# A two-layer transformer block with routed experts: the second layer's expert outputs summed over tokens in PSUM

## The edit

In the second layer the 64 lists are put into 24 sets of 128 slots: four whole lists (one set each), 20 middle lists in ten pairs (64 slots each), and 40 light lists of 32 slots, four to a set, two to a unit. That makes 34 units. The order is `LLPPLPLPLPLPLPLPLPLPWWWW`, L light, P pair, W whole. A set's rows are gathered and turned once, in two halves through one bank. The down products of a set are multiplied by the gate `mod[:, 5]` as they leave PSUM; a matrix SEL (slot against token, with the slot's weight where the slot holds the token) multiplies them on TensorE into four banks that hold the residual stream in token rows from the start. The scatter, the return of the rows and the weighing are gone from this layer, and the last norm's squares, root and scaling work on the four banks in token rows. The first layer's experts are as before.

```diff
-FULL = (24, 8)
+FULL = (24, 4)
+MIDDLE, LIGHT = 20, 40
+LAST_ORDER = 'LLPPLPLPLPLPLPLPLPLPWWWW'
...
+        if kind == 'P':
+            sets.append((FULL[1] + j, [((r, r + MIDDLE // 2), [(0, 64), (64, P)])]))
+        if kind == 'L':
+            n = LIGHT // 4
+            sets.append((FULL[1] + MIDDLE // 2 + j, [((r + 2 * n * g, r + 2 * n * g + n), [(64 * g, 64 * g + 32), (64 * g + 32, 64 * g + 64)])
+                                                     for g in range(2)]))
...
# TensorE
+                def set_up(r, strips, gus):
+                    for k in range(KD):
+                        for m, (a, b) in enumerate(strips):
+                            last = mm(bank[2][a:b].rearrange("p (g n) -> p g n", g=2), xgT[:, r, P * k + a:P * k + b],
+                                      gus[m][:, :, k, :], k == 0, k == KD - 1)
+                    last.then_inc(m_sem(l, 'up_done'), 1)
...
+                def add_set(r, q, last_set):
+                    for i in range(NLAT):
+                        for half in range(2):
+                            last = mm(bank[4 + 2 * i + half][:], SEL[:, q, P * i:P * i + P], yy[:, r, 512 * half:512 * half + 512], False, last_set)
...
+                    for u in range(n_units + 1):
+                        if u < n_units:
...
+                            set_up(n % 2, STRIPS[u], [expert_views(expert_slot(l, first_load[u] + m))[0] for m in range(len(units[u]))])
+                        turns = u + 1 < n_units and begins(u + 1)
+                        if u == 0:
+                            start_sum()
+                        if turns:
+                            turn_of_set(SET_OF[u + 1], 0, u)
...
+                        for n in range(N_SETS):
+                            if LAST_UNIT[n] == u - 2:
+                                accumulate(n)
+                        if u >= 1:
+                            down_of_unit(u - 1, 0)
+                        if turns:
+                            turn_of_set(SET_OF[u + 1], 1, u)
+                        if u >= 1:
+                            down_of_unit(u - 1, 1)
+                        if u < n_units:
...
+                            set_inner_turn(u % 2, unit_rows(u))
...
+                if latent(l):
+                    accumulate(N_SETS - 1)
# VectorE
+                def select(q, tok, w):
+                    dve.tensor_scalar(SEL[:, q, :], TOKENS, tok, w, ALU.is_equal, ALU.mult).then_inc(m_sem(l, 'sel_done'), 1)
+                def gated(n, rows, half):
+                    tt(yy[rows, n, 512 * half:512 * half + 512].rearrange("p (c t) -> p c t", t=SEQ),
+                       bank[1 + 2 * half][rows].rearrange("p (c t) -> p c t", t=SEQ), GATE[rows, 2 * half:2 * half + 2]
+                       ).then_inc(m_sem(l, 'yy_dve'), 1)
...
+                    for i in range(NLAT):
+                        wait('ACT', 'fin.sq', 0, i, 1)
+                        tt(FSS[:, 4 + i:5 + i], FSS[:, 2 * i:2 * i + 1], FSS[:, 2 * i + 1:2 * i + 2], ALU.add).then_inc(*done('DVE', 'fin.ss', 0, i))
+                        wait('ACT', 'fin.root', 0, i)
+                        dve.reciprocal(FRT[:, 2 + i:3 + i], FRT[:, i:i + 1]).then_inc(*done('DVE', 'fin.rstd', 0, i))
+                        wait('DVE', 'fin.rstd', 0, i)
+                        for half in range(2):
+                            stt(HR[:, i, 512 * half:512 * half + 512].rearrange("p (c t) -> p c t", t=SEQ),
+                                bank[4 + 2 * i + half][:].rearrange("p (c t) -> p c t", t=SEQ), FRT[:, 2 + i:3 + i],
+                                GAIN[:, 2 * half:2 * half + 2]).then_inc(*done('DVE', 'fin.rows', 0, i, half))
# GpSimd
+                    for n in range(N_SETS):
...
+                        gather_weights(n)
+                        if n + RING < N_SETS:
+                            pool.wait_ge(m_sem(l, 'xg_turned'), 2 * n + 2)
...
+                            gather_set(n + RING)
```

More of the change, by code:

```diff
@@ L30, with moe_sets, unit_rows, begins @@
 FIXED = 0
-FULL = (24, 8)
+FULL = (24, 4)
+MIDDLE, LIGHT = 20, 40
+LAST_ORDER = 'LLPPLPLPLPLPLPLPLPLPWWWW'
+def moe_sets():
+    first, count, sets = {'W': 0, 'P': FULL[1], 'L': FULL[1] + MIDDLE}, {'W': 0, 'P': 0, 'L': 0}, []
+    for kind in LAST_ORDER:
+        j = count[kind]
+        r = first[kind] + j
+        if kind == 'W':
+            sets.append((j, [((r,), [(0, P)])]))
+        if kind == 'P':
[4 more added lines that the diff above has]
+                                                     for g in range(2)]))
+        count[kind] += 1
+    assert [count[k] for k in 'WPL'] == [FULL[1], MIDDLE // 2, LIGHT // 4]
+    return sets
+SETS = moe_sets()
+N_SETS = len(SETS)
+SET_OF = [q for q, (_, units) in enumerate(SETS) for _ in units]
+STRIPS = [at for _, units in SETS for _, at in units]
+LAST_UNIT = [max(u for u, q in enumerate(SET_OF) if q == n) for n in range(N_SETS)]
+def unit_rows(u):
+    return slice(STRIPS[u][0][0], STRIPS[u][-1][1])
+def begins(u):
+    return u == 0 or SET_OF[u] != SET_OF[u - 1]
 def moe_units(l):
+    if l == DEPTH - 1:
+        return [ranks for _, units in SETS for ranks, _ in units]
     n, full = (NE - FULL[l]) // 2, FULL[l]
@@ L605, in load_modulation @@
                 for k in range(len(LATE) - 4, len(LATE)):
-                    sp.wait_ge(*after('DMA', f'modrow{k % 4}.out', 0, k))
+                    sp.wait_ge(*after('DMA', f'comb{k % 4}.modulation', 0, k))
                 for lw in range(DEPTH):
@@ L610, in load_modulation @@
                     for g in range(2):
-                        sp.dma_start(MODR[lw][g * n:g * n + n], src[g, MOD_FROM[lw]:48]).then_inc(*done('DMA', 'modturn.rows', 0, lw, g, by=16))
-            sp.dma_start(cst[:], io['cst']).then_inc(*done('DMA', 'cst.all', 0, by=16))
+                        sp.dma_start(MODR[lw][g * n:g * n + n], src[g, MOD_FROM[lw]:48]).then_inc(*done('DMA', 'x.modulation', 0, lw, g, by=16))
+            sp.dma_start(cst[:], io['cst'][:, 0:NC]).then_inc(*done('DMA', 'cst.all', 0, by=16))
             for s, name in enumerate(('x', 'ctx')):
@@ L622, in _ @@
             for l in range(DEPTH):
+                if l > 0:
+                    sp.wait_ge(*after('DMA', f'comb{NT - 1}.rows', 0, l - 1))
+                    sp.dma_start(TOKENS, io['cst'][:, NC:NC + SEQ]).then_inc(*done('DMA', 'cst.tokens', 0, by=16))
                 for lw, kind, j, _ in ring_chunks()[l][3 if l == 0 else 0:]:
@@ L625, in _ @@
                         load_modulation()
+                    if (lw, kind, j) == (1, 'out', 0):
+                        sp.wait_ge(*after('DMA', 'x.gate', 0))
+                        sp.wait_ge(*after('ACT', 'norm1.bias', 1, KD - 1))
+                        for n, (dst, src) in enumerate(((GATE, gate_row[0]), (GAIN, io['final_norm_g']))):
+                            sp.dma_start(dst, src.partition_broadcast(P).rearrange("p (c t) -> p c t", t=SEQ)
+                                         ).then_inc(*done('DMA', 'cst.final', 0, n, by=16))
                     load_chunk(lw, kind, j)
@@ L721, in build, with sets_walk @@
                             ('cum+', 'n+', 'rv+', 'rk+', 'qg+', 'kdec+'), ('cum', 'rv', 'rk', 'n', 'qg', 'kdec'))
+        def sets_walk(first, rows, out, inner):
+            n = len(SET_OF)
+            rows(0)
+            for u in range(n + 1):
+                if u < n:
+                    first(u)
+                if u + 1 < n and begins(u + 1):
+                    rows(SET_OF[u + 1])
+                if u >= 1:
+                    out(u - 1)
+                if u < n:
+                    inner(u)
         def first_visit(i, d):
@@ L868, in turn_late @@
             def turn_late(lw):
-                wait('DMA', 'modturn.rows', 0, DEPTH - 1, 1)
+                wait('DMA', 'x.modulation', 0, DEPTH - 1, 1)
                 n, o = 2 * (48 - MOD_FROM[lw]), bank[scan_bank(0, 3, 1, 'sn0')]
@@ L1282, in _ @@
                 n_units = len(units)
[L1284 to L1307, removed]
+                def lists_rest(o):
+                    wait('DVE', 'rt.list', l, CAP // 8 - 1)
+                    for h, q in ((0, 0), (0, 1), (1, 0), (1, 1)):
+                        at, to = HALF * q + 32 * h, HALF * h + 32 * q
+                        last = mm(o[to:to + 32, 0:full], LST[:, at:at + 32], PERM[:, 0:full])
+                    last.then_inc(*done('PE', 'rt.rest', l))
@@ new lines, in set_turn @@
+                def set_turn(r, half):
+                    for c in range(4 * half, 4 * half + 4):
+                        last = tr(bank[0][:, P * (c % 4):P * (c % 4) + P], xg[:, r, c::KD])
+                    last.then_inc(m_sem(l, 'xg_turned'), 1)
+                def set_up(r, strips, gus):
[4 more added lines that the diff above has]
+                    last.then_inc(m_sem(l, 'up_done'), 1)
@@ new lines, in set_inner_turn, with set_down @@
+                def set_inner_turn(r, rows):
+                    for c in range(2):
```

(154 more changed lines are left out.)

315 lines of the change are left out of this document (238 added, 77 removed).

## The program it belongs to

```python
def moe_ffn(x2, w_router, bias, w_gate, w_up, w_down, sw_gate, sw_up, sw_down):
    scores = jax.nn.sigmoid(x2 @ w_router)
    ...                                    # 4 of 8 groups, then 6 of the experts in them: idx
    wts = jnp.take_along_axis(scores, idx, axis=-1)
    wts = wts / jnp.sum(wts, axis=-1, keepdims=True) * ROUTED_SCALE
    ...                                    # each expert's list of tokens, in blocks: t_idx, wb, e
        xb = xpad[t_idx]
        hb = jax.nn.silu(xb @ w_gate[e]) * (xb @ w_up[e])
        yb = (hb @ w_down[e]) * wb[:, None]
        y = y.at[t_idx].add(yb)
    shared = (jax.nn.silu(x2 @ sw_gate) * (x2 @ sw_up)) @ sw_down
    return y[:T] + shared

# in each layer, behind the mixers
f = moe_ffn(rmsnorm(x, norm2_g[l]) * (1.0 + mod[:, 4]) + mod[:, 3], ...)
x = x + mod[:, 5] * f
# behind the last layer
return rmsnorm(x, final_norm_g)
```

## The kernel as it stood

| | |
|---|---|
| kernel, median of three | 2191.88 us |
| the profiled execution's own time | 2188.61 us |
| its span in the profile | 2186.8 us |
| mean granted TensorE clock | 0.979 |
| HBM read / written | 556.58 MB / 51.25 MB |

### Its profile

How to read it: one execution, slowest core, us unless ns; L and a number is a source line. 1 busy time by engine, 2 the same in 40 slices (tenths; PEclk the granted TensorE clock), 3 DMA queues, 4 the chain that set the end, 5 groups by cost and what they waited for, 6 DMA issues and landing times.

```text
span 2186.8 us, 34034 instructions
## 1 busy us (share of the span) xinstructions
PE 2023.6 (93%) x13958; PEld 1138.8 (52%) x13958; DVE 681.2 (31%) x1548; ACT 501.1 (23%) x1141; POOL 276.0 (13%) x323
## 2 busy tenths in 40 slices
PE   6999999999998999999999998999998888899988
PEld 3444567984443444444446566689763333333335
DVE  2031276651651111111114252766361111111113
ACT  3111275442301111111111212734211111111111
POOL 0001111210111111111110000022011111111110
PEclk9999999999999999999999999999999999999999
DMA  9698510001199999999986401100179999999983
GB/s 390 231 305 259 194 10 2 4 4 63 67 380 424 424 423 423 423 416 416 418 367 283 155 12 40 39 3 4 64 295 419 419 410 413 408 417 410 410 336 138
DMA packets 140551, 564.00 MB, mean 258 GB/s; under 512 B 27902, under 2 KB 65355, under 8 KB 90347
## 3 DMA queue, kind: packets, MB, share of 16 engines
q1 hardware_dynamic: 110443, 495.06, 56.1%
q0 software_dynamic: 24192, 38.54, 5.2%
q10 hardware_dynamic: 5760, 28.18, 3.2%
HBM read 556.58 MB, written 51.25 MB: 278 GB/s over the span
## 4 chain that ended last, share of the span: by engine, by line
PE 64%; DMA 23%; DVE 6%; SPq 2%; ACT 2%; issue 2%; ACTq 0%; DVEq 0%; POOLq 0%
PE bank L818 58%; DMA ring<-in_moe_w_up 11%; DMA arena<-in_moe_w_up 8%; PE bank L821 5%; DMA ring<-in_w_ada 2%; DMA ring<-y_rows 1%; DVE arena L1381 1%; SPq L594 1%; ACT arena L2081 1%; DMA arena<-y_rows 1%; DVE h_t L1381 1%; ACT L2081 1%; SPq L582 1%; DVE h_t L1384 1%; DVE arena L1954 0%
## 5 line engine op out<-in xcount | busy, mean ns | idle before, releaser
L818 PE MATMUL bank<-ring,arena 128*64 128x512 f32 (+4 forms) x2688 | 699.8, 509 | 52.1 <-DMA ring<-in_moe_w_up 36.0
L818 PE MATMUL bank<-arena 64*64 64x64 f32 (+6 forms) x5688 | 689.1, 318 | 40.6 <-DMA ring<-in_moe_w_up 14.9
L818 PEld LDWEIGHTS bank<-arena 64*64 64x64 f32 (+4 forms) x5688 | 348.2, 145 | 247.2 <-issue 222.9
L818 PEld LDWEIGHTS bank<-ring,arena 128*64 128x64 f32 (+3 forms) x2688 | 264.9, 149 | 319.2 <-issue 307.2
L2078 ACT ACTIVATE arena<-bank 128x256 f32<-128x256 f32 (+6 forms) x478 | 214.8, 461 | 541.9 <-PE bank L818 366.6
L1381 DVE TENSOR_TENSOR arena<-arena,bank 128x256 f32<-128x256 f32 (+2 forms) x112 | 47.6, 425 | 664.1 <-ACT arena L2081 643.7
L821 PEld LDWEIGHTS bank<-cst,arena 128*128 128x128 f32 (+2 forms) x1214 | 156.7, 176 | 140.0 <-issue 116.3
L821 PE MATMUL bank<-cst,arena 128*128 128x128 f32 (+2 forms) x1214 | 184.6, 288 | 9.5 <-ACT arena L2078 3.9
L818 PE MATMUL bank<-ring,h_t 128*128 128x384 f32 (+5 forms) x704 | 192.2, 429 | 0.0
L2546 POOL DMA_INDIRECT y_rows<-h_t,arena x80 | 79.9, 999 | 834.6 <-DVE h_t L2004 834.6
L2081 ACT ACTIVATE arena<-bank 128x256 f32<-128x256 f32 (+1 forms) x86 | 33.3, 387 | 637.8 <-PE bank L818 637.8
(11 more groups left out here) (192 smaller groups left out, 1317.4 us busy)
## 6 DMA issues: line engine op xcount, KB each, us to landing
ring<-in_moe_w_gate SPq DMA_DIRECT2D x78, 1024.0 KB, 17.2
ring<-in_moe_w_up SPq DMA_DIRECT2D x78, 1024.0 KB, 21.8
ring<-in_moe_w_down SPq DMA_DIRECT2D x78, 1024.0 KB, 17.8
arena<-in_moe_w_gate SPq DMA_DIRECT2D x50, 1024.0 KB, 17.3
arena<-in_moe_w_up SPq DMA_DIRECT2D x50, 1024.0 KB, 21.7
arena<-in_moe_w_down SPq DMA_DIRECT2D x50, 1024.0 KB, 17.1
ring<-in_w_ada SPq DMA_DIRECT2D x52, 576.0 KB, 6.0
ring<-in_w_in SPq DMA_DIRECT2D x12, 1152.0 KB, 11.6
```

The source lines that it names most:

```text
L818: return pe.matmul(o, a, b, start=first, stop=last)
```

## Measured

Run time stayed within half a per cent, up by 0.42%.

The changed kernel took 2203.95 us, the median of seven runs (2198.50 to 2207.18), beside 2194.17 us for the kernel before; the ratio is 1.0042, with a 95% interval of 1.0024 to 1.0060. The forecast was 2169 us. The profiled executions span 2196.7 us and 2186.8 us. One run of the kernel before took 5257.12 us and is in no ratio.

A forecast was written before the change was run, and what follows sets the result against it. Transfers bound the experts at 7.75 us each, then TensorE the four whole lists, ending at 2160 or 2161: 26 us less than before, 3 to 5 given back. Predicted 2169 us, 2153 to 2186 in 8 of 10 cases.

The forecast's parts named there:

- allowance for held-up transfers: Second layer's experts: 3 to 5 us given back for later released slots and the longer start together.
- the pace: Second layer's experts: transfers bound them, at about 7.75 us an expert instead of 7.99, with the scattered rows gone.
- The tail: After the last sum: squares, root, scaling and output write take 6 to 7 us, ending at 2160 or 2161.
- The light units: Light units: two 32-column strips run beside each other; one after the other would cost 10.7 us more in 20 units.
- The fit: Light set plus pair set: 42 us of TensorE's work fit under six experts' transfers, 46.5 us.
- The whole lists: Last four lists: TensorE 15.5 us each against 7.75 of transfer, a new bound; the last starts near 2136.
- The start: Before the second layer's first unit: a longer start, covered with later released slots by 3 to 5 us.
- the end of the last list: Last whole list: it starts near 2136, its products and sum end near 2154.

The follow-up runs named there:

- four variants of it: Changed kernel with whole lists spread over the order, 2168.18 us; three quarters of the sum left out, 2155.70; sum behind the down products, 2166.58; both edits, 2150.77.

## Looking back

### Why the prediction was wrong

The forecast was 2169 us, 25 faster, and the kernel became 10 us slower. The step that failed is the allowance for held-up transfers. The forecast let transfers set the pace at 7.75 us an expert and gave back only 3 to 5 us, for weight slots released later and for a longer start together. The 54 experts up to the last light set took 441.5 us instead of 418.5, 23 us more.

The main cause is where the sum stands. Issued ahead of the down products, it frees the weight slots 3.6 us later in two of three units, and the transfers ran at 388 GB/s. With the sum moved behind the down products and nothing else changed they ran at 420 GB/s, the same experts took 408.2 us, and the kernel took 2166.6 us instead of 2204.0, which is 1.2% faster than before. The place of the four whole lists costs time as well: spread over the order, with the sum where it was, the kernel took 2168.2 us. But the forecast had counted the whole lists at the end, so their place is not where it missed.

Point by point:

- *The tail.* The forecast said that without the scatter, the return of rows and the norm in columns, the end would come 6 to 7 us after the last sum. It came 6.0 us after it, where it had been 52.5 us after the last down product. Right.
- *The light units.* The forecast needed strips of 32 columns to run beside each other. A light unit's up products, 32 records, took 7.06 us, the same as a pair's 7.09 us with strips of 64. Right. The Trainium skill, in "TensorEngine Tiling (Array Packing)", section "Available Configurations", lists four tiles for 128x32; the trace agrees for two of them at a time.
- *The fit.* The forecast set 42 us of TensorE's work for a light set and a pair set against 46.5 us of transfers, and concluded that transfers keep the pace. The work was 43.8 us (15.6, 15.8 and 12.4 for the three units), 1.4 of them up products at the lower clock, so on average it did fit. The average hides the hold-up, which the kernel with the sum behind the down products puts at 33 us (441.5 to 408.2): the first two units take 15.6 and 15.8 us and the pair 12.4, against about 15 us of transfer each, and five slots hold two and a half units. A transfer of down weights that waits for its slot holds up the gate and up weights behind it, in one case 18 us, while a transfer lands in 11 to 14. Then TensorE waits, and starts the next unit late. Whether the same would vanish with the gate and up weights issued ahead of such a down transfer was not tested.
- *The clock*, which the forecast left out. Behind each of the nine waits of 3.5 to 5.2 us, up products took 8.4 to 9.9 us instead of 7.06. In one of these stretches matmuls start every 0.85 us instead of 0.43, the half level of 1.2 GHz beside 2.4 GHz. The Trainium skill, in "TensorE: Matmul & The Clock Gate", section "HAM oscillation — how this bites in real kernels", describes a kernel in which waits for transfers lower the clock for the work behind them; this trace agrees, by the 9.79 us behind a wait of 4.23 us. This cost some 20 us in the changed kernel and as much before, where it was part of the 7.99 us an expert from which the forecast started. With the sum behind the down products it cost 4 us, so of the 35 us between that kernel and the changed one, some 15 are this.
- *The whole lists.* The forecast took 15.5 us each; they took 14.8 to 15.6, and the last started 57.6 us after the last pair, not 62. From its start to the end of the last sum the forecast allowed 18 us. It took 27.0: a sum and the down products of the list before it, 7.2 us, and two short waits for VectorE had been left out.
- *The start.* The first unit started at 1633.0 us instead of 1624.4. Some 5 of the 8.6 us cannot be laid on the change with any safety, since they are no more than the scatter between executions: at one product of TensorE well ahead of the second layer's experts, the kernel before stood at 1198.5 us, the changed one at 1203.6, and the four variants of it, with the same program up to there, at 1198.5 to 1208.1. Some 3 us lie in front of the first unit, where the new turning of the residual stream takes 1.9.

In sum, from the forecast's end at 2160.5: 8.6 us for the start, 23 for the pace, 9 for the end of the last list, 4 less for the whole lists, which gives 2197, the span of the profile. Against before, the tail saved 46 us, the stage ahead of it took 48 us more and started 9 us later.

That the kernel with the sum behind the down products came within 3 us of the forecast is luck in part: its pace was 10 us better than the forecast's over the 54 experts, and its start 11 us later.

What stays open is the size. The 33 us are somewhat more than half of what the 16 sums in this stretch take in all (3.6 us each), and nothing in the forecast's averages gives that number. The two parts, paused transfers and the clock, are measured, but how they feed each other is read from the traces and was not tested alone.

### What to carry to other kernels

Where a ring of buffers is fed by transfers at full rate, compare not only the work per round with the transfer per round, but each unit's work with the time that the ring covers (this half is argued from the traces), and put work that frees a buffer ahead of work that frees none: the same instructions in the other order were worth 37 us here. Uneven units (15 us of work for 7.5 us of transfer) belong between units that wait, not at the end, where nothing hides them. An end that becomes shorter by 46 us is no gain if the stage ahead of it becomes longer by 48.

### What the runs showed of the hardware

- TensorE's clock fell behind waits for weights, and the longer ones cost each time: behind all nine waits of 3.5 to 5.2 us in the changed kernel the up products took 8.4 to 9.9 us instead of 7.06, behind one of 2.03 us 8.76, behind one of 0.84 us 7.09. The kernel before, with 24 waits of 2.4 us on average, lost as much in this way as the changed one with 11 of 4.0 us, some 20 us each (granted clock 0.96 and 0.95 from 1640 to 2100 us). With the sum behind the down products, 17 waits of 1.5 us on average cost 4 us (0.99).
- With the scatter gone and the slots free early, an expert's weights took 7.56 us. The bytes alone (3% fewer than the 7.99 us of before carried) had promised 7.75; the transfers also ran at 420 GB/s instead of 414.
- Executions of the changed kernel and its four variants reached the first unit of this stage 10 us apart (1629.1 to 1639.2), as much as the whole difference between the kernel before and the changed one. From the first unit to the end these two took 562.4 and 563.7 us. Spans are better compared from there.
